# A two-layer hybrid decoder step: TensorE's program placed in blocks, the last pair's key scores in two parts, and waits moved onto the matmuls

## The chip, the core and the metric

The kernel runs on one core of a Trainium2 chip. The metric is the device time of one execution in microseconds, as the median of several runs. Everything is float32; the large products run in the chip's fp32r format, each number split into a high and a low part, so that one product of the reference is three on TensorE (high by high, low by high, high by low).

## The reference, cut to what matters

A prompt of 256 tokens and a group of 8 samples of 8 new tokens (64 rows) go through two layers of width 1024; the kernel carries all 320 tokens together. Each layer:

```
x = x + 1/2 * SwiGLU_1(RMSNorm(x))             # 1024 -> 2 x 2816 -> 1024
z = RMSNorm(x) @ w_in                          # 1024 -> 2944, columns split among head groups
    A: 4 groups x 64, causal pooling (windows 2, 4, 8, 16), a small map per group
    B: 6 heads x 64, softmax attention; a sample sees 1024 cached keys and its 8 own
    C: 6 heads x 64, retention with a matrix state per head
x = x + concat(A, B, C) @ w_out
x = x + 1/2 * SwiGLU_2(RMSNorm(x))
```

The cached keys and values lie in pages of 128 rows, found through a page table. With 1024 past keys in blocks of 256 and the best three past blocks plus the own one, block selection matters for the samples. Outputs are the normalised x, and the new keys, values and states.

## The kernel before, in words

Each engine has a program of its own, written out by hand; semaphores tie them together. TensorE's program runs in this order for each layer: `ffn_in` and `ffn_out` (two loops, `Fori`), then a long stretch without a loop, here called the mixer, then `w_out`, then the second `ffn_in` and `ffn_out`. The Python loop over the layers is unrolled, so the mixer stands twice in the program.

In the mixer the product with `w_in` comes in twelve chunks, `mix(0)` to `mix(11)`. A chunk has two tiles of 128 columns (the last has one), a tile eight steps `k` of three products each, lines 1535 to 1537. Between the chunks stand the short pieces of the three head groups:

- `tokens(...)`: three transposes, line 1576, of keys or values from channel order into token order. `ZKR` and `ZVR` are the retention's keys and values; VectorE copies the first into `kr_tok` (line 1161, raises `kr_out`), ScalarE the second into `vr_tok` (line 807, raises `vr_out`).
- `transpose_p`, `scores`, `att_out`: the prompt's attention. `ret_scores`, `ret_out`, `smp_state`, `mean_squares`: the retention. VectorE masks what `ret_scores` leaves in banks 0 and 1 and raises `r_mask` (line 1172).
- `transpose_probs(p)` and `smp_out(p)` (line 1726, 72 matmuls): probabilities by cached values. `transpose_out(p)` (line 1737) turns the result.

Behind `mix(11)` there are no large products until `out_part` (the product with `w_out`). The order there is: `transpose_p(4)`, `transpose_p(5)`, `ret_scores(0)`, `att_out(2)`, `tokens(ZVR, 0)`, `sample_scores(3)`, the tokens ZKR 0, 1, 2 and ZVR 1, 2, two pooling products (line 1832), `ret_scores(1)`, `ret_out(0)`, `ret_scores(2)`, `ret_out(1)`, `smp_out(0)`, `ret_out(2)`, `smp_state(0)` and `(1)`, `transpose_probs(1)`, `smp_state(2)`, `mean_squares`, `transpose_probs(2)`, `smp_out(1)`, `transpose_out(0)`, `smp_out(2)`, `transpose_probs(3)`, and the first `out_part`.

SyncE issues most loads. It waits for `sc_done` of the last pair and then issues sixteen loads of cached values, 192 KB each (line 463). GpSimd issues others (line 646).

```
engine.wait_ge(semaphore, value)
engine.sem_inc(waited, 1)
```

Of the kernel before, what the change touches and what calls it, by code (L numbers as in the profile page):

```python
# [108 lines left out]
def build(nc, A, C, O):  # L109
# [8 lines left out]
    with ctx:  # L118
# [1287 lines left out]
        def _(pe):  # L1406
# [103 lines left out]
            for L in range(DEPTH):  # L1510
                half0 = L * (C_ALL // 2)
                norm = L * 3
                ffn_in(L, C_F1I, G_F1I, norm, h_hi, h_lo, L > 0)
                ffn_out(L, C_F1O, G_F1O, L * 2)
                def mix(c, tiles=None):

# [38 lines left out]
                def u_tokens():  # L1555
                    wait_apart(pe, qr_ok, L + 1)
                    for t in range(2):
# [5 lines left out]
                def spread_q():  # L1563

                    mixed(3)
                    wait_apart(pe, pre_in, L + 1)
                    for r in range(4):
# [48 lines left out]
                def past_states():  # L1616
                    wait_apart(pe, sm_in, L * 4 + 3)
                    wait_apart(pe, s0_loaded, L * 96 + 96)
                    wait_apart(pe, q_dec_ok, L + 1)
                    for f in range(3):  # L1620
# [45 lines left out]
                def smp_state(f):  # L1666
                    wait_apart(pe, vbd_ok, H * L + (2 * f + 2))
                    for block in range(2):
# [5 lines left out]

                def key_scores(p):

                    wait_apart(pe, kt_ok, L * 16 + p * 4 + 4)
                    for n in range(6):
                        slot, j = divmod(n, 2)
                        for g in range(4):  # L1680
                            c = (3 * (g % 2) + slot) * HD + 32 * j
                            at_q = 192 * g + 64 * slot + 32 * j
                            for r in range(4):
                                R = slice(32 * r, 32 * r + 32)
                                ins = pe.matmul(ps[32 * g:32 * g + 32, 2 + r, 0:256], q_sc[p][R, at_q:at_q + 32],  # L1685
                                                kbuf[k_home(p, g // 2)][R, :, c:c + 32], start=(n == 0), stop=(n == 5))
                    ins.then_inc(sc_done, 1)

# [8 lines left out]
                def transpose_probs(p):  # L1697
# [7 lines left out]
                    if p == 2:  # L1705
                        wait_apart(pe, st_smp, 3 * L + 3)
                    pe.transpose(ps[0:SMP, t_bank(p, 2), 384:512], sp[p][:, PAST_LEN:], ident[:]).then_inc(pt2_done, 1)
# [22 lines left out]
                def transpose_out(p):  # L1730

                    wait_apart(pe, o_evac, L * 4 + p + 1)
                    rows = ident[:].rearrange("p (b g s q) -> p b g s q", b=2, g=2, s=4)
# [36 lines left out]
                tokens(ZKA, 0, 7).then_inc(ka_tr, 1)  # L1770
                wait_apart(pe, sm_in, L * 4 + 1)
# [4 lines left out]
                wait_apart(pe, s_max, H * L + 2)  # L1776
                sample_scores(1)
# [16 lines left out]
                mix(9)  # L1794
                wait_apart(pe, oa_out, 3 * L + 1)
                tokens(ZKA, 2, 7).then_inc(ka_tr, 1)
# [6 lines left out]
                att_out(1)  # L1803
                wait_apart(pe, past_ok, L + 1)
                transpose_probs(0)
# [17 lines left out]
                wait_apart(pe, vr_out, 3 * L + 1)  # L1823
                tokens(ZVR, 1, 6).then_inc(vr_tr, 1)
                wait_apart(pe, kr_out, 3 * L + 1)
                tokens(ZVR, 2, 0).then_inc(vr_tr, 1)

                pe.wait_ge(pool_d, L + 1)
                wait_apart(pe, vr_out, 3 * L + 2)
                wait_apart(pe, kr_out, 3 * L + 3)  # L1830
# [3 lines left out]
                wait_apart(pe, vr_out, 3 * L + 3)  # L1834
                ret_scores(1)
                wait_apart(pe, pool_low, 2 * L + 1)
                ret_out(0)
                wait_apart(pe, r_mask, H * L + 4)
                ret_scores(2)
                ret_out(1)  # L1840
                wait_apart(pe, pool_low, 2 * L + 2)
                smp_out(0)
                ret_out(2)
                smp_state(0)
                smp_state(1)
                wait_apart(pe, sm_in, L * 4 + 4)
                wait_apart(pe, o_evac, L * 4 + 1)
                transpose_probs(1)
                smp_state(2)
                wait_apart(pe, pt2_evac, L * 8 + 4)  # L1850
                mean_squares((0, 1, 2))
                wait_apart(pe, st_smp, 3 * L + 2)
                transpose_probs(2)
                wait_apart(pe, st_prm, L + 1)
                smp_out(1)
                wait_apart(pe, pt2_evac, L * 8 + 6)
                transpose_out(0)
# [15 lines left out]
                early, late = (0, 1, 5, 6), (7, 2, 3, 4)  # L1873
                wait_apart(pe, o_std, 3 * L + 3)
                smp_out(2)
# [3 lines left out]
                out_part(0, (0,), early, True)  # L1879
                wait_apart(pe, ys_low, 4 * L + 1)  # L1880
                transpose_out(1)
                out_part(0, (1,), early, True)
                wait_apart(pe, ys_low, 4 * L + 2)
                transpose_out(2)
# [3 lines left out]
                out_part(1, (0,), early[:2], True)  # L1888
                wait_apart(pe, ys_low, 4 * L + 3)
                transpose_out(3)  # L1890
# [74 lines left out]
```

## Time and profile before

| | us |
|---|---|
| median of 3 runs | 1324.78 (1323.68 to 1326.86) |
| the profiled execution | 1329.16 |
| its span, first to last instruction | 1327.5 |
| TensorE busy | 1308.2 |
| VectorE, ScalarE, GpSimd busy | 764.2, 652.6, 236.9 |

The span is that of one profiled execution. Busy time of TensorE counts its matmuls (PE); the weight loads (PEld) run beside them. The mixer of layer 0 lies between about 258 and 412 us, that of layer 1 between about 910 and 1063 us. In a timeline a row is a run of like instructions; brackets at its end hold the idle time of the engine before it and what released it, and "issue" there means that the engine waited for nothing that the profile shows.

### The profile page before, as it was taken

Reading aid. Unit: us, or ns where it says so; the run is one execution under the profiler, and the core shown is the slowest. Engines: PE = TensorE matmul, PEld = TensorE weight load, DVE = VectorE, ACT = ScalarE, POOL = GpSimd, SP = SyncE. Lnnn points to the kernel's source line nnn. Section 1 sums busy time; section 2 is a strip of 40 time slices with the busy share of each in tenths; the row PEclk is TensorE's granted clock in tenths of the full one; section 3 lists DMA queues with packets and bytes.
Section 4 is the critical chain, followed back from the end, with each engine's and each line's share of the span. In section 5 each row is a group of like instructions: output and inputs, shape, how many; then the busy total and the mean of one; then the engine's idle time right before and its main releaser. Section 6 shows DMA issues by size and latency. Waiting matters only on the chain.

```text
span 1327.5 us, 27075 instructions
## 1 busy us (share of the span) xinstructions
PE 1308.2 (99%) x10985; PEld 1258.4 (95%) x10985; DVE 764.2 (58%) x787; ACT 652.6 (49%) x736; POOL 236.9 (18%) x375
## 2 busy tenths in 40 slices
PE   8999999999999999999999999999999999999998
PEld 6999999998868999999999999999897699999998
DVE  5555555676656655564555555565866665555433
ACT  6555543435435555553365555333445555555433
POOL 3000000357551100000101000012856220000010
PEclk9999999999989999999999999999999999999999
DMA  7555544558696444444445554446597944444442
GB/s 235 183 181 181 162 138 155 193 176 223 207 326 205 131 154 158 141 136 149 151 152 188 184 168 148 147 146 212 159 260 244 330 146 156 136 151 158 142 147 67
DMA packets 209821, 233.15 MB, mean 176 GB/s; under 512 B 14974, under 2 KB 202632, under 8 KB 209748
## 3 DMA queue, kind: packets, MB, share of 16 engines
q1 hardware_dynamic: 200508, 205.16, 48.2%
q0 software_dynamic: 9120, 26.94, 6.4%
q8 instruction: 51, 0.84, 0.3%
q14 instruction: 22, 0.18, 0.0%
q10 hardware_dynamic: 120, 0.03, 0.0%
HBM read 226.90 MB, written 5.32 MB: 175 GB/s over the span
## 4 chain that ended last, share of the span: by engine, by line
PE 94%; DMA 2%; DVE 2%; issue 1%; ACT 1%; SPq 1%; DVEq 0%; ACTq 0%
PE ps L1421 24%; PE ps L1419 24%; PE ps L1420 24%; PE ps L1535 4%; PE ps L1537 4%; PE ps L1536 4%; PE ps L1685 2%; PE ps L1726 2%; DMA kbuf<-in_cache_k 1%; PE ps L1867 1%; DMA w_raw<-in_ffn_w_in 1%; PE ps L1869 1%; PE ps L1868 1%; PE ps L1702 1%; PE ps L1493 1%
## 5 line engine op out<-in xcount | busy, mean ns | idle before, releaser
L685 ACT ACTIVATE w_hi<-w_raw 128x2048 fp32r<-128x2048 f32 x167 | 319.6, 1914 | 529.8 <-PE ps L1421 423.6
L999 DVE TENSOR_TENSOR w_lo<-w_raw,w_hi 128x2048 fp32r<-128x2048 f32 x159 | 364.8, 2294 | 198.4 <-ACT w_hi L685 193.8
L1419 PE MATMUL ps<-h_hi,w_hi 128*128 128x320 f32 x768 | 238.0, 310 | 3.0 <-DVE w_lo L999 2.3
L1421 PE MATMUL ps<-h_hi,w_lo 128*128 128x320 f32 x768 | 237.3, 309 | 0.0
L1420 PE MATMUL ps<-h_lo,w_hi 128*128 128x320 f32 x768 | 237.3, 309 | 0.0
L1419 PE MATMUL ps<-g_hi,w_hi 128*128 128x320 f32 x704 | 217.8, 309 | 0.0
L1421 PE MATMUL ps<-g_hi,w_lo 128*128 128x320 f32 x704 | 217.4, 309 | 0.0
L1420 PE MATMUL ps<-g_lo,w_hi 128*128 128x320 f32 x704 | 217.4, 309 | 0.0
L1420 PE MATMUL ps<-act_lo,w_hi 128*128 128x320 f32 x704 | 216.5, 308 | 0.0
L1421 PE MATMUL ps<-act_hi,w_lo 128*128 128x320 f32 x704 | 216.5, 308 | 0.0
L1419 PE MATMUL ps<-act_hi,w_hi 128*128 128x320 f32 x704 | 216.5, 308 | 0.0
L1419 PEld LDWEIGHTS ps<-h_hi,w_hi 128*128 128x128 f32 x768 | 144.2, 188 | 4.7 <-DVE w_lo L999 2.5
L1420 PEld LDWEIGHTS ps<-h_lo,w_hi 128*128 128x128 f32 x768 | 144.2, 188 | 0.1
L1421 PEld LDWEIGHTS ps<-h_hi,w_lo 128*128 128x128 f32 x768 | 144.2, 188 | 0.0
L1419 PEld LDWEIGHTS ps<-g_hi,w_hi 128*128 128x128 f32 x704 | 132.2, 188 | 0.2
L1420 PEld LDWEIGHTS ps<-g_lo,w_hi 128*128 128x128 f32 x704 | 132.2, 188 | 0.2
L1421 PEld LDWEIGHTS ps<-g_hi,w_lo 128*128 128x128 f32 x704 | 132.2, 188 | 0.0
L1421 PEld LDWEIGHTS ps<-act_hi,w_lo 128*128 128x128 f32 x704 | 131.9, 187 | 0.0
L1419 PEld LDWEIGHTS ps<-act_hi,w_hi 128*128 128x128 f32 x704 | 131.9, 187 | 0.0
L1420 PEld LDWEIGHTS ps<-act_lo,w_hi 128*128 128x128 f32 x704 | 131.9, 187 | 0.0
L1535 PE MATMUL ps<-h_hi,w_hi 128*128 128x320 f32 x368 | 116.2, 316 | 0.0
L1537 PE MATMUL ps<-h_hi,w_lo 128*128 128x320 f32 x368 | 113.7, 309 | 0.0
(303 smaller groups left out, 1748.8 us busy)
## 6 DMA issues: line engine op xcount, KB each, us to landing
w_raw<-in_ffn_w_in SPq DMA_DIRECT2D x87, 1024.0 KB, 5.1
w_raw<-in_ffn_w_out SPq DMA_DIRECT2D x32, 896.0 KB, 4.5
w_raw<-in_w_in SPq DMA_DIRECT2D x22, 1024.0 KB, 5.3
kbuf<-in_cache_k SPq DMA_DIRECT2D x96, 192.0 KB, 3.3
w_raw<-in_ffn_w_out SPq DMA_DIRECT2D x16, 1024.0 KB, 4.9
kbuf<-in_cache_v SPq DMA_DIRECT2D x44, 192.0 KB, 5.7
w_raw<-in_w_out SPq DMA_DIRECT2D x8, 1024.0 KB, 9.6
kbuf<-in_cache_k POOLq DMA_DIRECT2D x32, 192.0 KB, 2.8
```

The costliest lines, as they stand in the source:

```text
L685: act.activation(w_hi[:, slot, :], w_raw[:, slot, :], ACT.Copy).then_inc(hi_done, 1)
L999: dve.tensor_tensor(w_lo[:, slot, :], w_raw[:, slot, :], w_hi[:, slot, :].bitcast(F32), ALU.subtract).then_inc(split_done, 1)
L1419: pe.matmul(out, w_hi[:, slot, w], hi[:, k, :], start=(k == 0), stop=False)
L1420: pe.matmul(out, w_hi[:, slot, w], lo[:, k, :], start=False, stop=False)
L1421: ins = pe.matmul(out, w_lo[:, slot, w], hi[:, k, :], start=False, stop=(k == k_all - 1))
L1493: pe.matmul(ps[:, 6, 0:cols], ones[:], warm[:, 0:cols], start=True, stop=True)
L1535: pe.matmul(out, w_hi[:, c % 2, w], h_hi[:, k, :], start=(k == 0), stop=False)
L1536: pe.matmul(out, w_hi[:, c % 2, w], h_lo[:, k, :], start=False, stop=False)
L1537: ins = pe.matmul(out, w_lo[:, c % 2, w], h_hi[:, k, :], start=False, stop=(k == KT - 1))
L1685: ins = pe.matmul(ps[32 * g:32 * g + 32, 2 + r, 0:256], q_sc[p][R, at_q:at_q + 32], kbuf[k_home(p, g // 2)][R, :, c:c + 32], start=(n == 0 ...
L1702: ins = pe.transpose(ps[:, t_bank(p, j // 4), P * (j % 4):P * (j % 4) + P], sp[p][:, P * j:P * j + P], ident[:])
L1726: ins = pe.matmul(ps[32 * g:32 * g + n, out_bank(p), 0:192], pt_s[p % 2][0:rows, c:c + n], v, start=(j == 0), stop=(j == PAGES))
```

## The change

```diff
+                BLOCK = 256
+                FETCH = {2: 99, 5: 0, 11: 184}
+
                 def mix(c, tiles=None):
...
                     for a, k in steps:
+                        if c in FETCH and a == len(tiles) - 1 and k == 3:
+                            pe.addr_align(BLOCK, FETCH[c], 0)
...
-                def key_scores(p):
-
-                    wait_apart(pe, kt_ok, L * 16 + p * 4 + 4)
-                    for n in range(6):
+                def key_scores(p, parts=range(6)):
+
+                    if 0 in parts:
+                        pe.wait_ge(kt_ok, L * 16 + p * 4 + 4)
+                    for n in parts:
...
-                    ins.then_inc(sc_done, 1)
+                    if 5 in parts:
+                        ins.then_inc(sc_done, 1)
...
                 tokens(ZVR, 0, 6).then_inc(vr_tr, 1)
                 pe.wait_ge(pt2_evac, L * 8 + 2)
-                wait_apart(pe, s_max, H * L + 6)
-                sample_scores(3)
-                wait_apart(pe, r_mask, H * L + 1)
+                pe.wait_ge(s_max, H * L + 6)
+                pe.wait_ge(qp_ok, L * 4 + 4)
+                pe.wait_ge(sm_in, L * 4 + 3)
+                key_scores(3, range(3))
+                pe.wait_ge(r_mask, H * L + 1)
                 tokens(ZKR, 0, 0).then_inc(kr_tr, 1)
-                wait_apart(pe, r_mask, H * L + 2)
+                pe.wait_ge(r_mask, H * L + 2)
                 tokens(ZKR, 1, 1).then_inc(kr_tr, 1)
-                wait_apart(pe, oa_out, 3 * L + 3)
+                key_scores(3, range(3, 6))
+                own_scores(3)
+                pe.wait_ge(oa_out, 3 * L + 3)
                 tokens(ZKR, 2, 7).then_inc(kr_tr, 1)
...
```

## Rows read from the trace of the kernel before

**Rows 1.** The page, part 1: busy us, share of the span and instructions, by engine.
```profile
PE 1308.2 (99%) x10985; PEld 1258.4 (95%) x10985; DVE 764.2 (58%) x787; ACT 652.6 (49%) x736; POOL 236.9 (18%) x375
```

**Rows 2.** TensorE's timeline, layer 0, key scores: start us, us, engine, line, operation, count.
```profile
280.81 4.02 PE L1685 MATMUL ps<-kbuf,q_sc_a 32*32 32x256 f32 x192
...
301.85 3.44 PE L1685 MATMUL ps<-kbuf,q_sc_b 32*32 32x256 f32 x168 [0.25 <-issue]
305.81 0.48 PE L1685 MATMUL ps<-kbuf,q_sc_b 32*32 32x256 f32 x12 [0.52 <-issue]
...
335.90 0.71 PE L1685 MATMUL ps<-kbuf,tmp 32*32 32x256 f32 x28 [0.43 <-issue]
...
361.93 0.55 PE L1576 MATMUL ps<-ident,z 128*128 128x128 f32 x3
362.40 2.72 PE L1685 MATMUL ps<-kbuf,tmp 32*32 32x256 f32 x125
366.11 1.51 PE L1685 MATMUL ps<-kbuf,tmp 32*32 32x256 f32 x67 [0.99 <-issue]
```

**Rows 3.** The same for layer 1: pairs 0, 1 and 3.
```profile
937.36 0.65 PE L1685 MATMUL ps<-kbuf,q_sc_a 32*32 32x256 f32 x12 [0.39 <-issue]
...
954.72 4.02 PE L1685 MATMUL ps<-kbuf,q_sc_b 32*32 32x256 f32 x192
...
1013.75 4.01 PE L1685 MATMUL ps<-kbuf,tmp 32*32 32x256 f32 x192
...
1018.77 0.42 PE L1693 MATMUL ps<-k_own,q_bd 128*32 128x64 f32 x12 [0.77 <-issue]
```

**Rows 4.** TensorE's timeline in `smp_out`, both layers: the rows behind a gap.
```profile
381.80 0.51 PE L1726 MATMUL ps<-v_own,pt_s 64*32 64x192 f32 x4 [1.44 <-issue]
...
1030.05 1.01 PE L1726 MATMUL ps<-w_raw,pt_s 128*32 128x192 f32 x19 [0.90 <-issue]
...
1046.58 0.35 PE L1726 MATMUL ps<-v_c,pt_s 128*32 128x192 f32 x1 [1.09 <-issue]
```

**Rows 5.** The page, part 3, DMA queues: packets, MB, share of 16 engines.
```profile
q8 instruction: 51, 0.84, 0.3%
```

**Rows 6.** DMA queues from 372.9 to 379.3 us (first row), then 379 to 381.
```profile
q1 hardware_dynamic: 1308, 1.79, 78.9%
...
q8 instruction: 1, 0.02, 3.7%
```

**Rows 7.** Windows of TensorE: from:to, us, busy us (matmuls), granted clock, DMA share, GB/s.
```profile
366.11:381.80 15.69, 13.62 (x250) 1.00 0.99 330
305.81:335.90 30.09, 29.39 (x380) 1.00 0.90 248
```

**Rows 8.** Timeline of SyncE, layer 0: issue of the sixteen loads of cached values.
```profile
368.21 10.23 SPq L463 DMA_DIRECT2D kbuf<-in_cache_v  x16
```

**Rows 9.** Windows of TensorE in loops of `ffn_in` and `ffn_out`, columns as in rows 7.
```profile
450.00:590.00 140.00, 140.00 (x956) 1.00 0.45 149
629.00:676.00 47.00, 47.00 (x323) 1.00 0.45 148
```

**Rows 10.** Timeline of layer 0 around the tokens behind pair 3.
```profile
362.82 0.20 DVE L1172 TENSOR_TENSOR att_s<-ps,decay_s 64x64 f32<-64x64 f32 x1
...
367.92 1.88 PE L1576 MATMUL ps<-ident,z 128*128 128x128 f32 x15
...
369.48 0.86 ACT L807 ACTIVATE vr_tok<-ps 128x384 f32<-128x384 f32 x2 [3.41 <-PE ps L1576]
...
370.23 1.31 PE L1832 MATMUL ps<-tmp,wbd 128*128 128x320 f32 x4 [0.43 <-DVE kr_tok L1161]
```

**Rows 11.** TensorE's timeline ahead of `transpose_out(2)`, layer 0.
```profile
406.76 0.53 PE L1737 MATMUL ps<-ident,o_tok 128*64 128x16 f32 x12 [0.38 <-DVE h_lo L1355]
```

**Rows 12.** Windows behind `smp_out(0)`, both layers: us, busy PE PEld DVE ACT POOL, clock, DMA.
```profile
382.24:393.08 10.84, 10.84 (x70) 6.63 (x68) 4.74 (x12) 3.22 (x8) 1.62 (x4) 0.53 1.03 342
1032.91:1039.28 6.37, 6.16 (x71) 4.08 (x68) 3.63 (x12) 3.05 (x8) 0.66 (x3) 1.00 1.05 364
```

More of the change, by code:

```diff
@@ L1555, in u_tokens @@
                 def u_tokens():
-                    wait_apart(pe, qr_ok, L + 1)
+                    pe.wait_ge(qr_ok, L + 1)
                     for t in range(2):
@@ L1565, in spread_q @@
                     mixed(3)
-                    wait_apart(pe, pre_in, L + 1)
+                    pe.wait_ge(pre_in, L + 1)
                     for r in range(4):
@@ L1616, in past_states @@
                 def past_states():
-                    wait_apart(pe, sm_in, L * 4 + 3)
-                    wait_apart(pe, s0_loaded, L * 96 + 96)
-                    wait_apart(pe, q_dec_ok, L + 1)
+                    pe.wait_ge(sm_in, L * 4 + 3)
+                    pe.wait_ge(s0_loaded, L * 96 + 96)
+                    pe.wait_ge(q_dec_ok, L + 1)
                     for f in range(3):
@@ L1666, in smp_state @@
                 def smp_state(f):
-                    wait_apart(pe, vbd_ok, H * L + (2 * f + 2))
+                    pe.wait_ge(vbd_ok, H * L + (2 * f + 2))
                     for block in range(2):
@@ L1705, in transpose_probs @@
                     if p == 2:
[L1706 removed]
+                        pe.wait_ge(st_smp, 3 * L + 3)
                     pe.transpose(ps[0:SMP, t_bank(p, 2), 384:512], sp[p][:, PAST_LEN:], ident[:]).then_inc(pt2_done, 1)
@@ L1730, in transpose_out @@
                 def transpose_out(p):
-                    wait_apart(pe, o_evac, L * 4 + p + 1)
+                    pe.wait_ge(o_evac, L * 4 + p + 1)
                     rows = ident[:].rearrange("p (b g s q) -> p b g s q", b=2, g=2, s=4)
@@ L1770, in _ @@
                 tokens(ZKA, 0, 7).then_inc(ka_tr, 1)
-                wait_apart(pe, sm_in, L * 4 + 1)
+                pe.wait_ge(sm_in, L * 4 + 1)
                 scores(0)
@@ L1775, in _ @@
                 tokens(ZKA, 1, 7).then_inc(ka_tr, 1)
-                wait_apart(pe, s_max, H * L + 2)
+                pe.wait_ge(s_max, H * L + 2)
                 sample_scores(1)
@@ L1794, in _ @@
                 mix(9)
-                wait_apart(pe, oa_out, 3 * L + 1)
+                pe.wait_ge(oa_out, 3 * L + 1)
                 tokens(ZKA, 2, 7).then_inc(ka_tr, 1)
@@ L1803, in _ @@
                 att_out(1)
-                wait_apart(pe, past_ok, L + 1)
+                pe.wait_ge(past_ok, L + 1)
                 transpose_probs(0)
@@ L1814, in _ @@
                 pe.wait_ge(pt2_evac, L * 8 + 2)
-                wait_apart(pe, s_max, H * L + 6)
-                sample_scores(3)
-                wait_apart(pe, r_mask, H * L + 1)
+                pe.wait_ge(s_max, H * L + 6)
+                pe.wait_ge(qp_ok, L * 4 + 4)
+                pe.wait_ge(sm_in, L * 4 + 3)
+                key_scores(3, range(3))
+                pe.wait_ge(r_mask, H * L + 1)
                 tokens(ZKR, 0, 0).then_inc(kr_tr, 1)
-                wait_apart(pe, r_mask, H * L + 2)
+                pe.wait_ge(r_mask, H * L + 2)
                 tokens(ZKR, 1, 1).then_inc(kr_tr, 1)
-                wait_apart(pe, oa_out, 3 * L + 3)
+                key_scores(3, range(3, 6))
+                own_scores(3)
+                pe.wait_ge(oa_out, 3 * L + 3)
                 tokens(ZKR, 2, 7).then_inc(kr_tr, 1)
-                wait_apart(pe, vr_out, 3 * L + 1)
+                pe.wait_ge(vr_out, 3 * L + 1)
                 tokens(ZVR, 1, 6).then_inc(vr_tr, 1)
-                wait_apart(pe, kr_out, 3 * L + 1)
+                pe.wait_ge(kr_out, 3 * L + 1)
                 tokens(ZVR, 2, 0).then_inc(vr_tr, 1)
                 pe.wait_ge(pool_d, L + 1)
-                wait_apart(pe, vr_out, 3 * L + 2)
-                wait_apart(pe, kr_out, 3 * L + 3)
+                pe.wait_ge(vr_out, 3 * L + 2)
+                pe.wait_ge(kr_out, 3 * L + 3)
                 for t in range(2):
@@ L1833, in _ @@
                               start=True, stop=True).then_inc(pool_mm, 1)
-                wait_apart(pe, vr_out, 3 * L + 3)
+                pe.wait_ge(vr_out, 3 * L + 3)
                 ret_scores(1)
-                wait_apart(pe, pool_low, 2 * L + 1)
+                pe.wait_ge(pool_low, 2 * L + 1)
                 ret_out(0)
-                wait_apart(pe, r_mask, H * L + 4)
+                pe.wait_ge(r_mask, H * L + 4)
                 ret_scores(2)
                 ret_out(1)
-                wait_apart(pe, pool_low, 2 * L + 2)
+                pe.wait_ge(pool_low, 2 * L + 2)
                 smp_out(0)
@@ L1845, in _ @@
                 smp_state(1)
-                wait_apart(pe, sm_in, L * 4 + 4)
-                wait_apart(pe, o_evac, L * 4 + 1)
+                pe.wait_ge(sm_in, L * 4 + 4)
+                pe.wait_ge(o_evac, L * 4 + 1)
                 transpose_probs(1)
                 smp_state(2)
-                wait_apart(pe, pt2_evac, L * 8 + 4)
+                pe.wait_ge(pt2_evac, L * 8 + 4)
                 mean_squares((0, 1, 2))
-                wait_apart(pe, st_smp, 3 * L + 2)
+                pe.wait_ge(st_smp, 3 * L + 2)
                 transpose_probs(2)
-                wait_apart(pe, st_prm, L + 1)
+                pe.wait_ge(st_prm, L + 1)
                 smp_out(1)
-                wait_apart(pe, pt2_evac, L * 8 + 6)
+                pe.wait_ge(pt2_evac, L * 8 + 6)
                 transpose_out(0)
@@ L1873, in _ @@
                 early, late = (0, 1, 5, 6), (7, 2, 3, 4)
-                wait_apart(pe, o_std, 3 * L + 3)
+                pe.wait_ge(o_std, 3 * L + 3)
                 smp_out(2)
@@ L1879, in _ @@
                 out_part(0, (0,), early, True)
-                wait_apart(pe, ys_low, 4 * L + 1)
+                pe.wait_ge(ys_low, 4 * L + 1)
                 transpose_out(1)
                 out_part(0, (1,), early, True)
-                wait_apart(pe, ys_low, 4 * L + 2)
+                pe.wait_ge(ys_low, 4 * L + 2)
                 transpose_out(2)
@@ L1888, in _ @@
                 out_part(1, (0,), early[:2], True)
-                wait_apart(pe, ys_low, 4 * L + 3)
+                pe.wait_ge(ys_low, 4 * L + 3)
                 transpose_out(3)
```

## The prediction

> **What bounds the kernel now.** I read the page's shares first: TensorE is busy for 1308.2 us of the span, 99%, and VectorE, the next, for 58% [rows 1]. No other engine is near it, so the end moves only if TensorE stops idling or runs fewer or slower products. The change leaves the products as they are; what it can win is idle time, and the next view was therefore TensorE's own timeline, for the gaps between its matmuls. Ahead of the key scores, the sample scores and `smp_out` the releaser of eight gaps is "issue": the engine waited for no semaphore. In layer 0 they are 0.52 us after 168 of the 192 matmuls of pair 1, 0.43 before the last 28 of pair 2, 0.99 after 125 of pair 3 [rows 2] and 1.44 before the last four matmuls of `smp_out(0)` [rows 4]. In layer 1 they are 0.39 before the last 12 of pair 0, 0.77 after four of the 16 own scores of pair 3 [rows 3], 0.90 in `smp_out(0)` and 1.09 in `smp_out(2)` [rows 4]. Together 6.53 us.
>
> What are they? The page counts 51 packets of an instruction queue, 0.84 MB in all, so 16 KB each [rows 5]. One such packet lies just ahead of the end of the longest stall: none between 372.9 and 379.3 us, one between 379 and 381, and the stall ends at 381.80 [rows 4, 6]. And the places are evenly spaced. Between 366.11 and 381.80 TensorE ran 250 matmuls less the few that overlap the edges [rows 7]; each is a weight load and a matmul, which with the 12 waits that the code issues by themselves makes 512 slots. Between 305.81 and 335.90 it is 380 [rows 7], some 768 slots. So the program arrives in blocks of 256 slots, and a stall is an edge at which the next block has not landed.
>
> Now the rule for where it stalls. A pair's key scores are 384 slots in 4.02 us [rows 2], about 10.5 ns a slot, so 256 of them last 2.7 us. Counting back from a stall to the edge one block earlier gives, from edge to resumption, 3.13 us in pair 1 of layer 0 (edge 80 slots into the scores, 302.68 to 305.81), 3.8 in pair 3 (just ahead of 362.40, to 366.11) [rows 2] and 3.5 in pair 3 of layer 1 (135 slots in, 1015.2 to 1018.77) [rows 3]. A block needs 3.1 to 3.8 us from edge to use there. It stalls where two edges fall into one run of fast slots. Counted the same way, pair 0 of layer 0 and pair 1 of layer 1 have one edge, both 220 slots in, and run through without a gap [rows 2, 3]; so does pair 2 of layer 1, 213 slots in.
>
> Under the loads of cached values a block takes longer. The edge ahead of the stall of 1.44 us lies in `ret_out(0)` at about 372.9, so 8.9 us; the one ahead of 1030.05 is 1018.77, so 11.3 us. SyncE had begun its 16 page loads at 368.21 in layer 0 [rows 8], and the DMA share of that stretch is 0.99 [rows 7].
>
> **The placed blocks.** The three alignments put `k == 3` of the last tile of `mix(2)`, `mix(5)` and `mix(11)` at slots 99, 0 and 184 of a block, in both layers. Counting on (30 slots to the tile's end, 64 for `spread_q`, 48 a tile, one per separate wait), the one edge in pairs 0, 1 and 2 falls about 216, 218 and 211 slots into the scores. These are within nine slots of the pairs that don't stall. So 0.52 + 0.43 in layer 0 and 0.39 in layer 1 go: 1.34 us. What could eat it is a pair whose transposed keys come no sooner than now; no row shows more than the issue gaps, so I keep 1.34 and let the range hold a loss of 0.5.
>
> The padding costs a taken branch each, six in all, placed where 10 slots of products are ahead in the queue. Layer 0 pads 4, 116 and 157 slots, layer 1 144, 116 and 157. The trace has no such branch ahead of the mix; the nearest are the loops' back edges: some nine of `ffn_in`'s between 450 and 590 us and the one of `ffn_out`'s, over a body of 264 products or 528 slots, between 629 and 676, and TensorE is busy for all of both stretches [rows 9]. Bounds: 0, and, should the target have to be fetched at every branch that leaves its block (three of six), 3 x 3.1 to 3.8 = 11 us. I take 0.
>
> [...]
>
> **Pair 3 in halves.** The last pair's edges now fall four slots into `att_out(2)` and 32 slots into the second half. Between them lie the rest of `att_out(2)`, three transposes, 192 slots of scores, six transposes and 32 slots: 0.6 + 0.5 + 2.0 + 2 x 0.48 + 0.3 = 4.4 us, against the 3.5 to 3.8 us that a block needed there (estimated from the groups' times in this trace). That is enough by 0.6, so 0.99 and 0.77 go: 1.76 us. The next edge is in `ret_out(0)`, over 5 us later, and its fetch is asked for before SyncE's loads begin, since `sc_done` now comes after it.
>
> The two groups of `tokens` moved between the halves wait for the masks of heads 0 and 1, the second of them done at 363.02 [rows 10]; they come at about 364.5, so nothing waits. Two more changes of shape a layer (scores to transposes and back): three transposes ahead of the scores take 0.47 us against 0.376 for three of fifteen [rows 2, 10], so 0.1 each, +0.4 us in both layers. The gap of 0.43 us ahead of the pooling products is the third copy of `kr_tok` [rows 10]; two copies are now done early, but `vr_out` is next: ScalarE's second copy began at 369.48 right behind its transposes, and in the new order ends 0.3 us after TensorE's last transpose. Saved 0.13 a layer, 0.26. Net +0.14. SyncE's 16 loads wait for `sc_done`, which now stands behind two groups of transposes; with the stall gone the loads start some 0.2 us earlier than before, and `ret_out(0)` follows them about 1.0 us sooner, since less is left between.
>
> **What stays in `smp_out`.** From the new edge in `ret_out(0)` (slot 12 of 56) the next is 129 slots into `smp_out(0)`, in both layers. That is layer 0's place today (136), seven slots earlier. I take its 1.44 us for both: 0 in layer 0, +0.54 in layer 1 (1.44 - 0.90). Bounds for each: nothing, if the fetch slips in ahead of the loads, and 11.3 - 7.5 = 3.8 us, if it takes what layer 1's took over the 7.5 us from edge to edge. Layer 1's later edges also move to layer 0's, 82 slots into `smp_out(1)` and just behind `transpose_probs(3)`, where layer 0 shows no gap: -1.09. But layer 0, without that stall, waits 0.38 us for VectorE ahead of `transpose_out(2)` [rows 11]; layer 1 will too: +0.38.
>
> **The sum.** -1.34 - 1.76 + 0.14 + 0.54 - 1.09 + 0.38 - 0.1 = -3.2 us. The profiled execution took 1329.16 us, 1.66 around its span. But it held one stretch at half clock: the same 70 matmuls behind `smp_out(0)` took 10.84 us in layer 0 at a granted clock of 0.53 (1.2 GHz for nearly all of it) and 6.37 at 1.00 in layer 1 [rows 12], 4.47 us more. That is what separates it from the median, 1329.16 - 1324.78 = 4.38, so I take the median as a run without it. Prediction: 1324.78 - 3.2 = 1321.6.
>
> **Rivals.**
> 1. *The `smp_out` stalls go too.* The two 1.44 us vanish since the fetch lands in time: 1321.6 - 2.9 = 1318.7. For it: 7.5 us is twice what a block needs elsewhere. Against: 8.9 and 11.3 us measured in just this load.
> 2. *Half clock, slower.* The clock fell to 1.2 GHz right behind the 1.44 us gap, and not behind 0.90 and 1.09. The change moves layer 1's gap to layer 0's place, and the edge in `ret_out(0)` comes sooner after the loads start, so both may reach 1.5 us and more. [...] In one layer: 1321.6 + 4.5 = 1326.1; in both, 1330.6.
> 3. *The halves don't help.* 4.4 us is too short once the loads are on, some 0.5 us of each stall stays, and the `smp_out` gaps grow by 0.7 each: 1321.6 + 1.0 + 1.4 = 1324.0. For it: the margin is 0.6 us, and the DMA share is near 0.9 there.
> 4. *The blocks aren't placed as counted, or the branches fetch.* Edges fall elsewhere, or 3.1 us at up to three branches, less the queue ahead: about 1327.
>
> **Chances.** Forecast 0.48, rival 1 0.14, rival 2 0.14 (two thirds of it in one layer), rival 3 0.17, rival 4 0.07. Below 0.2% (2.6 us) this kernel can't be told from no change. Faster: rival 1 and four fifths of the forecast, 0.52. Same: the rest of the forecast (0.10), rival 3, a third of rival 2 and half of rival 4, 0.35. Slower: 0.13. Range 1317.8 (all eight gaps and 0.4 us more gone) to 1327.0.
>
> **What would show it.** In the timeline after: four pairs a layer whose 192 matmuls show no "issue" gap; a 16 KB packet some 2 us ahead of each remaining one; the `smp_out(0)` gap in both layers 64 or 65 matmuls in; none in `smp_out(2)`; TensorE's clock at 1.00 throughout or not. Wrong: a gap in the products behind an alignment, a gap in the second half of pair 3, an `smp_out(0)` gap far from 1.44.

## The result, and the profile after

The changed kernel took 1329.4 us (median of 20 runs, 1325.0 at the least) beside 1326.8 for the kernel before: ratio 1.0023, 95% interval 1.0012 to 1.0034. One of the 20 runs took 7217 us and is left out of the ratio. Two later rounds beside before gave 1.0012 (0.9998 to 1.0027) and 1.0026 (1.0011 to 1.0041). I had forecast 3.2 us faster. It is some 2.5 us slower.

What the change set out to do, it did. The first fence is TensorE's timeline after it: pairs 1 and 2 of layer 0, pair 3 of layer 0 in its halves, and pairs 0 and 3 of layer 1 (columns as in [rows 2]).

```profile
299.95 4.02 PE L1691 MATMUL ps<-kbuf,q_sc_b 32*32 32x256 f32 x192
...
329.74 4.00 PE L1691 MATMUL ps<-kbuf,tmp 32*32 32x256 f32 x192 [0.50 <-DVE kbuf L1116]
...
359.53 2.13 PE L1691 MATMUL ps<-kbuf,tmp 32*32 32x256 f32 x96
361.59 0.88 PE L1581 MATMUL ps<-ident,z 128*128 128x128 f32 x6
362.39 2.13 PE L1691 MATMUL ps<-kbuf,tmp 32*32 32x256 f32 x96
...
366.28 1.05 PE L1843 MATMUL ps<-tmp,wbd 128*128 128x320 f32 x3 [0.30 <-ACT vr_tok L807]
...
929.09 4.02 PE L1691 MATMUL ps<-kbuf,q_sc_a 32*32 32x256 f32 x192
...
1008.85 2.12 PE L1691 MATMUL ps<-kbuf,tmp 32*32 32x256 f32 x96
1011.71 2.12 PE L1691 MATMUL ps<-kbuf,tmp 32*32 32x256 f32 x96
```

No pair has an issue gap any more, against the gaps in [rows 2, 3]. TensorE starts pair 3 of layer 0 at 359.53 and not at 362.40. Of these 2.9 us, 1.6 were there before the mixer began (its first product starts at 248.96 and not at 250.54), where the change does nothing; they are the spread between two executions. The next fence is everything that TensorE waited for over the whole span (us in total, times, longest).

```profile
PE ps L1709 <- ACT sp_c L842: 6.8, 2, 3.4
PE ps L1733 <- DMA kbuf<-in_cache_v: 4.5, 2, 2.7
PE ps L1493 <- DVE warm L1068: 1.7, 1, 1.7
PE ps L1419 <- DVE w_lo L999: 1.3, 1, 1.3
PE ps L1843 <- ACT vr_tok L807: 0.6, 2, 0.3
PE ps L1691 <- DVE kbuf L1116: 0.5, 1, 0.5
PE ps L1653 <- ACT o_sq L835: 0.4, 2, 0.2
```

No line says "issue": all eight gaps are gone, those in `smp_out` too [rows 4]. In their place stand two new waits in each layer, 11.3 us in all: for pages of cached values in `smp_out(1)` (1.82 and 2.67 us) and for ScalarE's exponentials at `transpose_probs(3)` (3.38 and 3.41). Why ScalarE is late is in its own timeline, first before, then after (layer 0):

```profile
397.51 0.19 ACT L842 ACTIVATION_READ_ACCUMULATOR sp_c<-sp_c,ss 128x1 f32 x1
397.61 1.90 ACT L685 ACTIVATE w_hi<-w_raw 128x2048 fp32r<-128x2048 f32 x1
```

```profile
387.11 0.19 ACT L842 ACTIVATION_READ_ACCUMULATOR sp_c<-sp_c,ss 128x1 f32 x1
392.65 1.91 ACT L685 ACTIVATE w_hi<-w_raw 128x2048 fp32r<-128x2048 f32 x1 [5.35 <-DMA w_raw<-in_w_out]
394.47 0.49 ACT L842 ACTIVATE sp_c<-sp_c,ss 128x256 f32<-128x256 f32 x1
```

Line 685 splits the first MB of `w_out`, in the middle of the exponentials of pair 3. Before, the weights had landed when ScalarE came to it; after, it stands 5.35 us. Its load is issued sooner and lands later. These are the DMA rows of that one issue (KB, us from issue to landing), layer 0 before and after:

```profile
w_raw<-in_w_out SPq DMA_DIRECT2D x1, 1024.0 KB, 9.3
```

```profile
w_raw<-in_w_out SPq DMA_DIRECT2D x1, 1024.0 KB, 16.0
```

In layer 1 it is 9.9 and 16.9. And the clock, in windows after the change (columns as in [rows 7], with the other engines' busy times between):

```profile
382.00:393.00 11.00, 8.73 (x169) 6.32 (x167) 5.85 (x6) 5.11 (x12) 5.38 (x10) 1.00 1.06 362
...
396.00:400.00 4.00, 4.00 (x19) 3.96 (x20) 3.88 (x6) 2.62 (x9) 0.00 (x0) 0.57 1.07 301
...
1044.00:1052.00 8.00, 5.88 (x33) 5.51 (x33) 6.15 (x7) 4.90 (x16) 0.00 (x0) 0.57 0.95 253
```

The DMA share is 1.06 while TensorE stands, and around the end of the 3.4 us waits the granted clock is 0.57 in both layers: 0.5 for 3.4 us from 396.4 and for 6.8 us from 1044.9, 1.0 in the rest of the windows. Before, only layer 0 had such a stretch [rows 12]. In layer 1 the page loads began 3.9 us ahead of before (1014.40 against 1018.34), but `smp_out(3)` only 0.1 us ahead (1054.44 against 1054.55). The two profiled executions took the same time, 1329.06 and 1329.16 us: the difference shows in the medians, and the traces show what happens within a run.

### The profile page after: what moved, and what is told of

Read it like the earlier page. It is cut to its first block, busy times and chain, and to the rows that moved or that the text cites. A ratio compares the mean times of both kernels' runs of the same rounds, so it can differ in the third digit from the quotient of the medians.

```text
span 1327.4 us, 27033 instructions
## 1 busy us (share of the span) xinstructions
PE 1305.9 (98%) x10985; PEld 1260.0 (95%) x10985; DVE 763.9 (58%) x787; ACT 653.2 (49%) x736; POOL 238.7 (18%) x375
## 4 chain that ended last, share of the span: by engine, by line
PE 92%; DMA 4%; DVE 1%; SPq 1%; issue 1%; ACT 1%; POOL 0%; DVEq 0%; ACTq 0%; POOLq 0%
PE ps L1421 24%; PE ps L1420 24%; PE ps L1419 24%; PE ps L1540 4%; PE ps L1542 4%; PE ps L1541 4%; DMA w_raw<-in_w_out 2%; PE ps L1691 2%; DMA w_raw<-in_ffn_w_in 1%; PE ps L1733 1%; PE ps L1878 1%; DMA kbuf<-in_cache_k 1%; PE ps L1879 1%; PE ps L1880 1%; SPq L401 1%
```

## The experiments

All times are medians beside the kernel before on the same chip, which lay between 1325.9 and 1327.5. "Ratio" is to it, with its 95% interval.

**1. Each part alone.** Alignment alone (`p1`), halves alone (`p2`), waits alone (`p3`), each put into the kernel before.

```diff
 p1: +  if c in FETCH and a == len(tiles) - 1 and k == 3:
     +      pe.addr_align(BLOCK, FETCH[c], 0)
 p2: +  key_scores(3, range(3)); tokens 0, 1; key_scores(3, range(3, 6)); own_scores(3)
 p3: -  wait_apart(pe, ...)
     +  pe.wait_ge(...)            (all of TensorE's)
```

> The kernel before plus the three alignments alone; pair 3 keeps its 192 matmuls in one piece and the waits stay as they were. My theory, T1 (everything that TensorE gains up to the last key scores runs into loads: SyncE's page loads ahead of smp_out(1), and w_out, which ScalarE's split waits for in the middle of exps(3)): the issue gaps in the scores of pairs 0 to 2 go (1.34 us), those of pair 3 at least shrink, TensorE is 1.5 to 3 us ahead at the last pair, and idles again in smp_out(1) or at transpose_probs(3) for about as much; no faster than before, -0.5 to +2.5 us. Rival T4 (the halves with their changes of shape and order are what costs): without them this is 2 us or more faster than before. Rival T3 (waits that hang on the products): likewise faster by 2 us or more, since the waits here are the old ones.

> The kernel before plus the two halves of pair 3 alone, no alignment, old waits. T1: the gaps of pairs 0 to 2 stay, those of pair 3 move to wherever the edges now fall; TensorE is at most 1.5 us ahead at pooling and what it is ahead is lost to the page loads; -0.5 to +1.5 us against before. T4 (the halves cost): +1.5 to +3 us against before, with the loss visible between the first half and the pooling products, whose time then grows.

> The kernel before with TensorE's separate waits put onto the products themselves, no alignment, pair 3 in one piece. Theory: about 20 slots a layer fewer, so the blocks' edges move by up to 20 slots and some of the eight issue gaps grow and others go; their sum stays between 4 and 9 us and the time within 1.5 us of before. Rival T3 (a weight load or product that waits costs more than a wait by itself): new idle stretches without an issue releaser at the changed lines, and +1.5 to +3 us.

`p1` 1328.1, ratio 1.0000 (0.9978 to 1.0022); `p2` 1328.2, 1.0003 (0.9984 to 1.0021); `p3` 1327.9, 1.0001 (0.9984 to 1.0018). None alone can be told from before. The traces are not alike, though. In `p1` every gap within the scores is gone, pair 3 in one piece included, but it stands 1.91 and 2.18 us in `smp_out(0)` without a releaser, and behind the second the clock is at half for 13.7 us. The waits for the pages and for `w_out` that I expected there did not come, beyond 0.59 us at `smp_out(3)`. In `p2` the gaps of pairs 0 to 2 stay behind the same products, but their lengths change: they are 0.43 us together, against 1.34 before and 1.73 in `b4` (below), whose program is the same up to there. The edges are fixed by the program; what they cost is not. `p3`, of which I expected only moved edges, has no gap in `smp_out(0)` at all and already the waits of the changed kernel:

```profile
PE ps L1702 <- ACT sp_c L842: 5.5, 2, 3.5
PE ps L1726 <- DMA kbuf<-in_cache_v: 3.1, 2, 1.7
```

It does have gaps at other edges: 0.97 us in pair 3 of layer 0, 0.42, 0.60 and 0.74 in layer 1. So it is the third part, costed at -0.1 us, that takes the stalls out of `smp_out(0)`, and with that comes the late `w_out`.

What ran can be counted, on the first line of each page and in the traces' records. The kernel before ran 27075 instructions, `p1` 27081, `p3` 27027, the changed kernel 27033. The six more of `p1` are branches of TensorE (54 against 48), all at the line of the alignment, three a layer; its `q8` brought 54 packets, 0.88 MB, against 51 and 0.84. So the program is longer by the padding, 694 slots by the prediction's count, and none of the padding runs. The 48 fewer of `p3` are semaphore instructions of TensorE (202 against 250): 24 a layer, where I had counted about 20. Before, 43 a layer are those of `wait_apart`. No other instruction of TensorE holds more than one wait, in any run; of the 250, 42 hold two, none more. `b4`, with one `wait_apart` a layer more on GpSimd, ran 27077. Weight loads are as many as matmuls, 10985 each in every run, and the 768 calls of `key_scores` are 1536 of each.

**2. Where the wait for w_out is taken.** In the changed kernel the split moved behind all exponentials (`a1`), or GpSimd's `v_d` loads held until the first MB of `w_out` has landed (`a2`).

```diff
 a1: -  exps(3, (0, 1)); mix_hi(12); exps(3, (2, 3, 4))
     +  exps(3); mix_hi(12)
 a2:    wait_apart(pool, pt2_done, NB * L + 4)
     +  wait_apart(pool, w_landed[0], (L * (C_ALL // 2) + C_WO // 2) * 16 + 16)
        load_v_all(6)
```

> The kernel after, with ScalarE's program changed in one place: the split of the first w_out weights comes behind all of exps(3) and not between its first two heads and its last three. T1: sm_exp(3) no longer waits for w_out, the gap of 3.4 us at transpose_probs(3) goes in both layers and the clock's fall behind it with it; 1329.4 becomes 1321 to 1325, and the wait in smp_out(1) of 1.8 and 2.7 us stays. Rival T2 (bandwidth alone: a fixed number of bytes has to come between the last scores and the out projection, whoever waits for them): TensorE waits the same 3.4 us a layer somewhere behind, 1328 to 1330.

> The kernel after, with GpSimd's eight v_d loads held until the first w_out load has landed; ScalarE's order is that of after. T1 (the v_d loads in w_out's flight are what stretches it from 9.3 and 9.9 us to 16.0 and 16.9): w_out lands after 10 to 12 us, the gap at transpose_probs(3) falls from 3.4 to under 1 us in both layers, and the time is 1322 to 1326. If the delay comes from the page loads ahead of it alone, w_out still takes 15 us or more and the gap stays. T2: v_d lands later by as much, and smp_out(3) waits for it 2 us or more a layer; 1328 to 1331.

`a1` 1330.0, ratio 1.0012 (0.9992 to 1.0032); `a2` 1332.3, 1.0039 (1.0021 to 1.0056). TensorE's rows with the largest wait, layer 0, `a1` and then `a2`:

```profile
397.94 0.41 PE L1877 MATMUL ps<-h_hi,w_hi 128*128 128x320 f32 x1 [3.36 <-DVE w_lo L998]
```

```profile
405.76 0.53 PE L1734 MATMUL ps<-v_d,tmp 128*32 128x192 f32 x2 [5.07 <-DMA kbuf<-in_cache_v]
```

In `a1` the gap at `transpose_probs(3)` went and came back just behind it, with the same length, at the first product of `w_out`. My theory that the place of the split makes the loss fell. In `a2` `w_out` did land after 11.3 and 12.5 us, as the theory had it, and the wait for it was gone; but `smp_out(3)` then stood 5.07 and 3.88 us. So I asked next not who waits, but what comes in which order.

**3. The order of the bytes.** From the first page load to the last, the changed kernel moves 12.12 MB in layer 1 in 35.5 us:

```profile
DMA packets 8751, 12.12 MB, mean 341 GB/s; under 512 B 2618, under 2 KB 7482, under 8 KB 8745
```

GpSimd's `v_e` loads, which `smp_out(2)` reads, are issued in layer 0 from 372.73 to 377.73 us, while the 16 pages that `smp_out(1)` reads, begun at 365.11, take 20.4 us to land. They were held until `smp_out(0)` is done: in the changed kernel (`a4`), in the one before (`b4`), and together with `a1` (`a3`).

```diff
     wait_apart(pool, r_done, H * L + H)
 +   wait_apart(pool, pv_done, (NB // 2) * L + 1)
     load_v_all(5)
```

> The kernel after, with one wait more on GpSimd: its eight v_e loads (values of smp_out(2)) are held until smp_out(0) is done. The runs so far say that from the last key scores on the DMA engines are full (share 1.04 to 1.09, 12.2 MB in 36 us), and that moving the split or the v_d loads only moves TensorE's wait. Theory T6 (the order in which the bytes come, not their sum, makes the waits; TensorE's own work from the last scores to smp_out(3) is 30.5 us, the loads' some 33): the 16 pages land 3 to 4 us sooner, so the wait in smp_out(1) (1.8 and 2.7 us) goes; w_out gets no more bytes ahead of it than before, so the gap at transpose_probs(3) shrinks to 0 to 2 us; 1319 to 1325 us. Rival T2 (bytes alone): the wait in smp_out(1) turns up again at smp_out(2) or at w_out; 1328 to 1331.

> The kernel before with the same wait ahead of GpSimd's v_e loads. Here TensorE comes to smp_out(1) just behind the last page (0.2 us in layer 1) and does not wait. T6: the pages land 3 us sooner and nothing waits for them, so the time stays, -1.5 to +1 us; the issue gaps in smp_out may shrink, since a fetch meets fewer bytes. T2: the same. If v_e itself then comes too late for smp_out(2), +1 to +4 us and a wait there.

> The kernel after with the v_e loads held and ScalarE's split of w_out behind all of exps(3). T6: w_out is now needed only by the first products of the out projection, some 2 us behind transpose_probs(3), so whatever gap the held loads leave there shrinks by up to 2 us; 1318 to 1323. T2: 1328 to 1331, with the wait ahead of the out projection.

`a4` 1324.1, ratio 0.9981 (0.9965 to 0.9997). `a3` 1323.1, 0.9980 (0.9961 to 0.9999). The two can't be told apart; what they share is the held `v_e`. `b4` 1329.6, 1.0020 (1.0002 to 1.0038), with a wait of 2.48 us for `v_e` in layer 1. By these medians the same line gains 5 us on the changed kernel and costs 2 on the one before. TensorE's waits in `a3`:

```profile
PE ps L1733 <- DMA v_e<-in_cache_v: 3.1, 2, 1.6
...
PE ps L1733 <- DMA kbuf<-in_cache_v: 1.7, 1, 1.7
```

11.3 us of waits for loads (ScalarE's for `w_out` among them) have become 4.8. With `a3` as the base, four more: half of `v_e` held (`a7`), the same with the second MB of `w_out` behind the last pages (`a8`), that alone with all of `v_e` held (`a10`), and the page numbers read ahead of the wait (`a9`).

```diff
 a7:     load_v(5, 0); wait_apart(pool, pv_done, ...); load_v(5, 1)
 a8/a10: square(w_out, slot 0); wait_apart(sp_e, pv_done, ... + 2); load_v(7, 6); square(w_out, slot 1)
 a9:     both page_numbers(...) ahead of wait_apart(pool, pv_done, ...), then the eight loads
```

> The kernel after with ScalarE's split behind all of exps(3), and four of GpSimd's eight v_e loads held until smp_out(0) is done (with all eight held, TensorE waited 1.5 us a layer for them at smp_out(2), and the pages had come 2.7 us early). T6: no wait of more than 0.5 us in smp_out(1) and smp_out(2); what is left is the wait for v_d and the last pages at smp_out(3), 0 to 2 us; 1319 to 1323. T2 (bytes alone): the 1.5 us turn up at smp_out(3) instead; 1323 to 1325.

> The same as the run with half of v_e held, and the second MB of w_out, which no product reads before the end of smp_out(3), issued behind the six page loads of unit 7 that smp_out(3) reads. T6: w_out's first MB and v_d land 2 to 3 us sooner and the wait at smp_out(3) goes, but the second MB lands some 8 to 10 us after smp_out(2), close to where its first products stand: 1318 to 1322 if it comes in time, 1322 to 1326 if TensorE waits for it behind smp_out(3).

> The changed kernel with v_e held and the split behind exps(3), and the second MB of w_out issued behind the six page loads of unit 7. There the last pages landed 0 to 0.2 us ahead of smp_out(3), which waited 0.1 and 1.7 us for v_d and them, and the second MB 6 us ahead of its products. Theory: v_d and the pages land 2 us sooner, the waits at smp_out(3) go, the second MB is late by 0 to 3 us behind smp_out(3): 1321 to 1326. With v_e not held, the same exchange gained nothing (1331.2).

> The changed kernel with all eight v_e loads held until smp_out(0) is done and ScalarE's split behind all of exps(3), and now GpSimd reads the eight page numbers ahead of that wait. The first v_e load went out 1.4 us behind the end of smp_out(0); about 1 us of that should go, and with it about 1 us of the 1.55 us wait at smp_out(2) in each layer: 1321 to 1323 us against 1323.1 for the version that reads them behind the wait. Rival: the loads go out sooner but are served behind the pages and w_out as before, and the wait stays 1.5 us: 1323 to 1324.

`a7` 1330.3, 1.0029 (1.0009 to 1.0048): a miss; four loads let through early cost all that holding eight had won. `a8` 1331.2, 1.0036 (1.0018 to 1.0055), and `a10` 1329.0, 1.0014 (0.9998 to 1.0030), both above what I had expected: the waits at `smp_out(3)` go, but in `a10` TensorE stands 1.4 and 2.6 us for the first MB of `w_out` and, in layer 0, 1.9 more for the second. `a9` 1323.4, 0.9985 (0.9966 to 1.0004): the waits at `smp_out(2)` are 1.81 and 1.25 us, as with 1.56 and 1.52; nothing gained.

The landings make one table. Each number is us behind the first page load of its layer (layer 0 / layer 1), from issue and landing times.

| kernel | 16 pages landed | w_out issued | v_d issued | w_out landed |
|---|---|---|---|---|
| before | 20.7 / 21.8 | 14.3 / 14.9 | 23.1 / 20.3 | 23.6 / 24.8 |
| `p1` | 21.2 / 20.2 | 14.8 / 15.1 | 20.2 / 24.1 | 24.3 / 23.3 |
| `q1` (below) | 20.4 / 20.7 | 13.9 / 13.7 | 19.3 / 19.1 | 23.4 / 23.8 |
| after | 20.4 / 21.3 | 11.5 / 11.6 | 16.9 / 17.0 | 27.5 / 28.4 |
| `p3` | 21.1 / 21.4 | 12.4 / 13.1 | 17.8 / 18.5 | 28.4 / 28.1 |
| `a7` | 21.1 / 21.9 | 11.5 / 11.9 | 16.9 / 17.0 | 28.3 / 28.9 |
| `a2` | 19.9 / 21.0 | 11.5 / 11.6 | 23.9 / 25.1 | 22.9 / 24.0 |
| `a3` | 15.9 / 15.7 | 11.5 / 11.6 | 18.4 / 18.6 | 21.5 / 21.2 |
| `a3` again | 16.2 / 16.5 | 11.5 / 11.6 | 18.5 / 18.5 | 23.6 / 24.9 |

With `v_e` not held, the pages take 19.9 to 21.9 us whenever `w_out` is issued. Where nothing delays it, `w_out` lands some 3 us behind them; 1 MB at 365 GB/s, the rate before from 1042 to 1052 us, takes 2.9 us, so it seems to be moved behind them on SyncE's queue (an estimate). What decides is `v_d`. Where its first load is issued at most 1.7 us ahead of the last page's landing, `w_out` lands 2.9 to 3.1 us behind the pages; at 2.2 us ahead (`p2`, layer 1) 4.3 us; where it is 3.0 us or more ahead (`p3`, `a1`, `a7`, `a8` and the three traces of the changed kernel), 6.6 to 7.4 us. `a2` is the test: with `v_d` held, `w_out` is back at 3.0 us. The 4 us between are about what the 1.5 MB of `v_d` take at 365 GB/s, an estimate. Why the change comes between 1.7 and 3.0 us stays open. In `a3` the pages come 5 us sooner; `w_out` is then on its way with `v_e` (issued from 378.44 to 383.44 us in layer 0) and lands 5.5 to 8.4 us behind them, still 3.5 to 7 us sooner than in the changed kernel. `v_d` follows TensorE (`transpose_probs(1)`), 5.4 us behind the issue of `w_out` at the full clock; the faster TensorE gets there, the earlier `v_d` cuts in (16.9 and 17.0 us after the change, 23.1 and 20.3 before).

**4. Why the stalls in smp_out went.** The changed kernel with six waits, from those of the pooling products to that of `smp_out(0)`, put back as separate ones.

```diff
 q1: vr_out + 2, kr_out + 3, vr_out + 3, pool_low + 1, r_mask + 4, pool_low + 2:
     -  pe.wait_ge(...)
     +  wait_apart(pe, ...)
```

> The kernel after with the six waits between the pooling products and smp_out(0) put back as separate ones. In every kernel so far with separate waits (before, alignment alone, halves alone) an instruction packet of layer 0 comes 2.1 to 2.3 us into smp_out(0), and TensorE stands still in it for 1.4 to 1.9 us; in every one with the waits on the products it comes 0.5 to 1.3 us ahead of smp_out(0), and there is no stall. Theory T7: a separate wait holds the sequencer, and so the crossing of the edge that asks for the next block; these six are the ones that matter: the packet comes 3 us later and the stall of 1.4 to 2.2 us in smp_out(0) is back in both layers. The time stays within 1.5 us of after or is lower, since TensorE waits for the loads behind it anyway. Rival: the order of the last pair did it, and the packet stays ahead of smp_out(0).

> The kernel after, unchanged, beside the next three on the same chip: 1328 to 1331 us, the idle stretches in smp_out(1) and at transpose_probs(3) as before, the place and length of the half-clock stretches open.

`q1` 1327.6, 1.0012 (0.9994 to 1.0031); the changed kernel beside it 1329.4. Both stalls are back, ahead of the 64th product:

```profile
381.43 0.34 PE L1733 MATMUL ps<-v_w,pt_s 128*24 128x192 f32 x1 [1.89 <-issue]
...
1029.88 0.34 PE L1733 MATMUL ps<-v_w,pt_s 128*24 128x192 f32 x1 [1.61 <-issue]
```

In layer 0 its instruction packet starts at 378.95, 2.2 us into `smp_out(0)` (376.74); in the changed kernel at 372.00, 1.2 us ahead of it (373.17). `p3`, with the old order of the last pair, has it 0.5 us ahead (375.46, 375.91), so it is not the order that moves it. That a separate wait holds the sequencer on its way to the edge is my reading; what the runs show is that these six waits put the packet 3.4 us later.

From the start of such a packet to the product that resumes it is 2.2 to 2.6 us at all eight gaps of the kernel before and at both of `q1`: 303.46 to 305.81 at a DMA share of 0.02, 379.36 to 381.80 and 378.95 to 381.43 with the engines full. So the full engines did not stretch this part, and `b4`, with `v_e` held, has the gaps of 1.44 and 0.91 us in `smp_out(0)` all the same. What differs is when the packet starts.

Behind the stalls `w_out` lands after 23.4 and 23.8 us, as before the change, and the waits in `smp_out(1)` and at `transpose_probs(3)` are gone; 1.79 and 1.62 us at `smp_out(3)` stand in their place. By the medians the stalls of 1.6 to 1.9 us cost nothing: they hold `v_d` back relative to the pages.

The second trace of the changed kernel has the waits in `smp_out(1)` (1.99 and 1.71 us) and at `transpose_probs(3)` (1.75 and 3.64), and one more that I had overlooked, ahead of pair 2 of both layers:

```profile
PE ps L1691 <- DVE kbuf L1116: 4.4, 2, 2.3
```

There TensorE waits for transposed keys, and VectorE, which transposes them, for the loads of cached keys (6.2 us in layer 0). It was 0.27 us before and 0.50 in the first trace. So part of what the placed blocks save can be lost before the last scores too.

**5. What alignment and halves are worth.** `a3` without the three alignments (`c1`), and with pair 3 in one piece (`c2`).

> The changed kernel with v_e held and the split behind exps(3), without the three alignments; the waits stay on the products and pair 3 in halves. If the alignments are worth what I priced, issue gaps of 0.5 to 1 us come back in up to three pairs a layer and the time is 1324.5 to 1327, that is 1.3 to 3.5 us over the version with them (1323.1). Rival (the edges' stalls are hidden by the loads behind): 1322.5 to 1324.

> The changed kernel with v_e held and the split behind exps(3), with pair 3 in one piece. If the halves are worth what I priced, pair 3 has one edge with a stall of 0 to 1 us a layer or two edges, and the page loads start sooner by the two groups of transposes (about 1 us) but TensorE has the same work: 1323 to 1325.5. Rival (the halves cost, since they put sc_done and with it the page loads 1 us later in a stretch that the loads bound): 1320.5 to 1322.5, faster than with the halves by 1 to 2 us.

`c1` 1325.9, 1.0003 (0.9986 to 1.0020), beside `a9` with 1323.4 on the same chip. The gaps are back:

```profile
303.95 0.69 PE L1689 MATMUL ps<-kbuf,q_sc_b 32*32 32x256 f32 x23 [0.21 <-issue]
...
333.72 0.71 PE L1689 MATMUL ps<-kbuf,tmp 32*32 32x256 f32 x27 [0.21 <-issue]
```

and 0.72 in pair 3, 0.69 in layer 1: 1.8 us. By the medians the alignments are worth 2.6 us, with intervals that overlap; `c1` also has the lower mean clock (0.9952 against 0.9963) and waits 1.1 to 1.7 us longer for `v_e` in each layer. So the gaps are shown, their worth in time is not. `c2` 1324.2, 0.9983 (0.9969 to 0.9998): only one issue gap of 0.08 us in pair 3. With the alignments in, the halves win 0.8 us by the medians, which I can't tell from nothing.

**6. The best version beside both.**

> The changed kernel with all eight v_e loads held until smp_out(0) is done and ScalarE's split behind all of exps(3), again: 1322 to 1325 us, 0.1 to 0.3% under before and 0.3 to 0.5% under the changed kernel. If its first figure was chance, it lies within 1 us of before.

> The changed kernel beside it: 1328 to 1331 us. In the trace w_out lands 27 us or more behind the first page load in both layers, and TensorE waits 1.7 us or more in smp_out(1) and again at transpose_probs(3).

`a3` again: 1324.4, ratio 0.9986 (0.9972 to 0.9999). The changed kernel beside it: 1328.7; its `w_out` lands after 27.3 and 27.9 us, and it waits 1.58 and 2.21 us in `smp_out(1)` and 3.40 and 1.76 at `transpose_probs(3)`. `a3` is faster than both, by 1.5 us, barely clear of noise, and by 4.3.

## Why the prediction was wrong, point by point

- *The placed blocks*, -1.34, and *pair 3 in halves*, -1.76 + 0.14: right as far as they go. No gap is left in any pair. But their size was that of one execution: the same three edges of pairs 0 to 2 cost 1.34 us in the trace I read, 1.73 in `b4` and 0.43 in `p2`. From the mixer's first product to the first page load of layer 0 TensorE takes 1.5 us less than before (116.15 against 117.67), in layer 1 the same (115.58 and 115.55), where six more transposes now stand ahead of it. And the halves' part would have come from the alignments alone (`p1`, `c2`).
- *What stays in smp_out*, +0.54 - 1.09 + 0.38: failed. I counted the edge rightly (`q1` stalls just there) and took 1.44 us for it; the changed kernel does not stall there at all. The 8.9 and 11.3 us, read as a block that takes longer under the loads, were the wrong reading: the part from the packet's start on is 2.4 and 2.5 us there, as elsewhere, and the rest lies ahead of the packet; at which edge a packet is asked for no trace shows. The +0.38 came in `p1` (0.37 and 0.35 us), but not in the changed kernel, which comes to `transpose_out(2)` behind the longer waits. This was rival 1, given 0.14; its mechanism came true, its time did not.
- *Waits at the products*, -0.1: this is the step that made it so. I looked at slots and at what queues behind a waiting product. Here it let the next block's packet start 3.4 us earlier relative to `smp_out(0)` (`q1`).
- *The sum* is where the forecast broke. It took every us that TensorE saves as saved at the end. Behind the last scores that does not hold: in layer 1 before, the DMA share is 1.02 to 1.10 from 1022 to 1052 us, up to 2.5 us ahead of `smp_out(3)`. It stands in [rows 7] and [rows 12] too (0.99, 1.03 and 1.05), and I drew nothing from it for when the loads land. The pages landed 0.18 us ahead of `smp_out(1)` in layer 1 before (1040.18, 1040.36). A row for that margin was missing among mine, as was one for `w_out`, 1 MB read by ScalarE in the middle of the exponentials. In layer 1 TensorE was 7.2 us ahead at 1025.7 (1.6 of it from before the mixer of layer 0) and 0.26 at 1051.4; lost are 2.67 + 3.41 in the two waits and 2.4 at half clock, less the 1.09 in `smp_out(2)` that went and some 0.4 of smaller differences.
- *The base*: I took 1324.78, the median of three, as a run without half clock. The traces have the clock as a share only, 0.5 for 10.2 us from 382.5 before; no run shows a figure in GHz. Over 155 runs before has a mean granted clock of 0.9960 and a mean of 1327.1 us; the changed kernel 0.9944 and 1329.4 (42 runs). Within before's runs 0.001 of clock goes with 1.1 us. So some 1.9 of the 2.3 us between these means go with the clock, which in the traces falls behind or in the new waits. That is a correlation, not an experiment: no run here changes the clock alone. `a3`, at the clock of before (0.9961 over its two rounds), has a mean of 1324.7, 2.4 us less than before.
- *Rival 2* had the sign, but the wrong gap: not the one in `smp_out(0)`, which went, but those for the loads. Its price was too high: the stretches in the trace of the changed kernel last 3.4 and 6.8 us and cost 1.6 and 2.4 us, not 4.5 each. *Rivals 3 and 4* did not come.

`q1` and the changed kernel differ in six waits, and at the same edge one stands 1.9 us and the other not at all. Elsewhere the edges of `p3`, whose TensorE has no `wait_apart` either, still cost 0.42 to 0.97 us.

## What to carry to other kernels

Before adding up TensorE's stalls, look at the DMA share behind them: where it is near 1 (1.02 to 1.10 here), list for each wait the landing time of what it needs, and the margin to its first reader. Here the faster engine had `v_d` issued at 17 us and not at 20 to 23, on a second queue, and `w_out`, which is needed first, landed at 27.5 and 28.4 us and not at 23.6 and 24.8; mend that order along with the speedup. And price a wait moved from its own instruction onto a product by where the sequencer then stands (here a packet came 3.4 us earlier), not by the slot it saves.

## What the runs showed that I had not expected

- The same extra wait on GpSimd gains 5 us in one kernel and costs 2 in the other, whose TensorE comes to `smp_out(0)` 2 to 3 us later in the mixer.
- No single length of a gap decides over the clock. It fell behind gaps of 1.44 us (before) and 1.56 (`a3`), behind one of 3.4 and within the other (after), and not behind 1.82 and 2.67 (after), 1.89 and 1.61 (`q1`) or 1.81 (`a9`); in `p2` it fell behind 1.44 us in layer 0 and not behind 1.43 in layer 1. The stretches around the mixers last 3.4 to 13.7 us. What else decides stays open.
- Six taken branches a run over padding, in every kernel with the alignments, show no gap of their own: TensorE's products run through each of them without a pause. In the changed kernel the first is at 266.33 us, 2.6 us and 17 matmuls ahead of the aligned product, where I had put 10 slots; the other five are 17 matmuls and 2.3 to 2.6 us ahead of theirs.
- A packet of the program took 2.2 to 2.6 us from its start to the product that waited for it, whether the DMA engines were idle or full.
